# Rolling GpSimd's gather and scatter sequence of 32 experts into a loop, with column copies and another order

**Profile.** The page is one execution under the profiler, slowest core; times in us unless marked ns, Lnnn a source line. Parts: engine busy times, 40 slices in busy tenths (PEclk is TensorE's granted clock), DMA queues, the critical chain, the costliest instruction groups (busy, mean ns, idle before and its releaser), DMA issues.

```text
span 1761.9 us, 26050 instructions
## 1 busy us (share of the span) xinstructions
PE 1647.5 (94%) x9491; PEld 1471.9 (84%) x9491; DVE 1029.0 (58%) x1780; ACT 835.8 (47%) x1210; POOL 140.0 (8%) x163
## 2 busy tenths in 40 slices
PE   5999999999999999999999998599999999999960
PEld 4899899999998999999999886488888888888850
DVE  5322466665655332114224455688898989888847
ACT  5000355555555331113112222477778787778833
POOL 1100000000000100000000112101111111111000
PEclk9999999999999999999999999699999999999985
DMA  5242111111111311123113522799999999999907
GB/s 160 80 120 84 40 49 37 48 48 36 36 36 47 101 37 48 48 91 101 47 41 123 165 82 102 259 373 386 378 376 374 377 377 384 377 380 373 364 32 288
DMA packets 187892, 304.16 MB, mean 173 GB/s; under 512 B 29364, under 2 KB 91032, under 8 KB 187552
## 3 DMA queue, kind: packets, MB, share of 16 engines
q1 hardware_dynamic: 172688, 267.27, 43.1%
q0 software_dynamic: 15152, 36.18, 5.6%
HBM read 286.97 MB, written 35.19 MB: 183 GB/s over the span
## 4 chain that ended last, share of the span: by engine, by line
PE 92%; DVE 4%; DMA 2%; ACT 1%; issue 1%; POOLq 1%; SPq 0%; POOL 0%; ACTq 0%
PE bank L998 10%; PE bank L669 9%; PE bank L671 9%; PE bank L670 9%; PE bank L986 7%; PE bank L988 7%; PE bank L987 7%; PE bank L814 6%; PE bank L815 5%; PE bank L816 5%; PE bank L763 2%; PE bank L944 2%; PE bank L946 2%; PE bank L948 2%; PE bank L977 2%; PE bank L773 2%
## 5 line engine op out<-in xcount | busy, mean ns | idle before, releaser
L1803 DVE TENSOR_TENSOR e_lo<-e_raw,e_hi 128x2048 fp32r<-128x2048 f32 x192 | 434.2, 2289 | 67.2 <-ACT e_hi L1296 64.7
L1296 ACT ACTIVATE e_hi<-e_raw 128x2048 fp32r<-128x2048 f32 x192 | 366.1, 1926 | 59.3 <-PE bank L988 37.3
L986 PE MATMUL bank<-e_hi,xT_hi 128*128 128x512 f32 x512 | 206.0, 402 | 5.0 <-DVE xT_lo L1808 5.0
L1080 ACT ACTIVATE w_hi<-w_raw 128x1024 fp32r<-128x1024 f32 x68 | 71.7, 1054 | 285.5 <-PE bank L671 252.6
L669 PE MATMUL bank<-h_hi,w_hi 128*128 128x344 f32 x624 | 202.6, 325 | 1.1 <-DVE h_lo L1414 1.1
L988 PE MATMUL bank<-e_hi,xT_lo 128*128 128x512 f32 x512 | 202.9, 396 | 0.0
L987 PE MATMUL bank<-e_lo,xT_hi 128*128 128x512 f32 x512 | 202.6, 396 | 0.0
L670 PE MATMUL bank<-h_lo,w_hi 128*128 128x344 f32 x624 | 199.8, 320 | 0.0
L671 PE MATMUL bank<-h_hi,w_lo 128*128 128x344 f32 x624 | 199.7, 320 | 0.0
L814 PE MATMUL bank<-h_hi,w_hi 128*128 128x344 f32 x576 | 196.6, 341 | 2.0 <-DVE w_lo L1395 2.0
L815 PE MATMUL bank<-h_lo,w_hi 128*128 128x344 f32 x576 | 184.1, 320 | 0.0
(11 more groups left out here) (314 smaller groups left out, 3020.5 us busy)
## 6 DMA issues: line engine op xcount, KB each, us to landing
e_raw<-in_w_e_gate_dram SPq DMA_DIRECT2D x64, 1024.0 KB, 10.2
e_raw<-in_w_e_up_dram SPq DMA_DIRECT2D x64, 1024.0 KB, 11.0
e_raw<-in_w_e_down_dram SPq DMA_DIRECT2D x64, 1024.0 KB, 10.9
w_raw<-in_w_in_dram SPq DMA_DIRECT2D x104, 256.0 KB, 3.2
f_y<-expert_rows SPq DMA_DIRECT2D x16, 512.0 KB, 10.7
a_spill<-y_sb POOLq DMA_DIRECT2D x8, 516.0 KB, 2.9
a_raw<-a_spill SPq DMA_DIRECT2D x2, 2064.0 KB, 9.6
x_tok<-in_x_prompt_dram SPq DMA_DIRECT2D x4, 1024.0 KB, 10.7
```

The costliest lines, as they stand in the source:

```text
L986: pe.matmul(out, xT_hi[:, par, kk, :], wh, start=kk == 0, stop=False)
L1296: A.activation(e_hi[:, slot % 4, :], e_raw[slot][:, :], ACT.Copy).then_inc(e_hi_done, 1)
L1803: V.tensor_tensor(e_lo[slot][:, :], e_raw[slot][:, :], e_hi[:, slot % 4, :].bitcast(F32), ALU.subtract).then_inc(e_lo_done, 1)
```

**Starting point.**

| what | value |
|---|---|
| time, median of 3 | 1764.27 us (1763.4 to 1764.36) |
| profiled execution | 1763.4 us, span 1761.9 us |
| PE busy | 1647.5 us (94%) |
| DVE busy | 1029.0 us (58%) |
| ACT busy | 835.8 us (47%) |
| POOL busy | 140.0 us (8%) |
| chain that ended last | PE 92%, DVE 4%, DMA 2% |

**Task.**

```python
def hier_moe(h, w_rg, b_rg, w_re, b_re, w_gate, w_up, w_down):
    ...
    top_val, top_idx = lax.top_k(e_in, TOP_K)
    w_top = jax.nn.softmax(top_val, axis=-1) * p_grp[:, None]
    ...
    def run_block(args):
        xb, e = args
        return (jax.nn.silu(xb @ w_gate[e]) * (xb @ w_up[e])) @ w_down[e]

    ys = lax.map(run_block, (xs.reshape(n_blocks, MOE_BLOCK, D_MODEL), block_expert))
    ys = ys.reshape(-1, D_MODEL)[dest] * w_flat[order][:, None].astype(x.dtype)
    out = jnp.zeros((m, D_MODEL), x.dtype).at[t_s].add(ys)
```

**Change tried.** GpSimd's expert loop is written as a hardware loop of 15 passes over two experts, with the last two experts behind it. An indirect DMA in the loop takes its offsets from a fixed column: a small GpSimd copy brings the column of this expert from gidx to gcol, or from lst to scol, GpSimd waits on its own semaphore col_done for it, and a dummy operation (carry, one element a partition) follows in the loop. Each step e now waits until buffer e has been turned, gathers expert e+2, waits for the result of expert e and scatters it. The scatter of e thus stands directly behind the gather of e+2, and ahead of the gather of e+3.

```diff
--- before.py
+++ after.py
@@ -331,7 +331,7 @@
         silu_done, act_done = sem("silu_done"), sem("act_done")
         aT_psum, aT_hi_done, aT_lo_done = sem("aT_psum"), sem("aT_hi_done"), sem("aT_lo_done")
         xT_psum, xT_hi_done, xT_lo_done = sem("xT_psum"), sem("xT_hi_done"), sem("xT_lo_done")
-        final_step, y_stored, scattered = sem("final_step"), sem("y_stored"), sem("scattered")
+        final_step, y_stored, col_done, scattered = sem("final_step"), sem("y_stored"), sem("col_done"), sem("scattered")
         idle_ready, idled, v_free = sem("idle_ready"), sem("idled"), sem("v_free")
         gathered = [sem(f"gathered{i}") for i in range(2)]
         v_loaded, v_col, v_idx, v_gathered, v_xpsum, v_xT_done = (sem("v_loaded"), sem("v_col"), sem("v_idx"), sem("v_gathered"),
@@ -605,31 +605,52 @@
             pool.memset(idle_in[:, :], 0.0).then_inc(idle_ready, 1)
             pool.wait_ge(idle_ready, 2)
 
+            def gather(e, par, first):
+                if not first:
+                    pool.wait_ge(xT_psum, e - 1)
+                pool.tensor_copy(gcol[:, par:par + 1], gidx[:, bass.ds(e, 1)]).then_inc(col_done, 1)
+                return par
+
             def carry(k=0):
 
                 return pool.tensor_tensor(idle_out[:, k:k + 1], idle_in[:, :], idle_in[:, :], ALU.add)
 
-            def gather_rows(e):
-
-                pool.indirect_dma_start(out=xg[:, e % 2, :], out_offset=None, in_=xn_dram,
-                                        in_offset=bass.IndirectOffsetOnAxis(ap=gidx[:, e:e + 1], axis=0),
-                                        bounds_check=T - 1, oob_is_err=False).then_inc(gathered[e % 2], 16)
-
-            def scatter_rows(e):
-                pool.wait_ge(y_stored, e + 1)
-                pool.indirect_dma_start(out=y_dram, out_offset=bass.IndirectOffsetOnAxis(ap=lst[:, e:e + 1], axis=0),
+            def gather_rows(par):
+                pool.indirect_dma_start(out=xg[:, par, :], out_offset=None, in_=xn_dram,
+                                        in_offset=bass.IndirectOffsetOnAxis(ap=gcol[:, par:par + 1], axis=0),
+                                        bounds_check=T - 1, oob_is_err=False).then_inc(gathered[par], 16)
+
+            def scatter_rows():
+                pool.indirect_dma_start(out=y_dram, out_offset=bass.IndirectOffsetOnAxis(ap=scol[:, 0:1], axis=0),
                                         in_=y_out[:, :], in_offset=None, bounds_check=2 * T - 1, oob_is_err=False).then_inc(scattered, 16)
 
             for e in range(2):
+                gather(e, e, True)
+                pool.wait_ge(col_done, e + 1)
                 gather_rows(e)
-            for e in range(NE):
-                if e + 2 < NE:
-                    pool.wait_ge(xT_psum, e + 1)
-                    gather_rows(e + 2)
-                if e >= 2:
-                    scatter_rows(e - 2)
-            for e in range(NE - 2, NE):
-                scatter_rows(e)
+
+            def step_e(e, par, more):
+
+                if more:
+                    gather(e + 2, par, False)
+                    pool.wait_ge(col_done, e * 2 + 3)
+                    carry()
+                    gather_rows(par)
+                    pool.wait_ge(y_stored, e + 1)
+                    pool.tensor_copy(scol[:, 0:1], lst[:, bass.ds(e, 1)]).then_inc(col_done, 1)
+                    pool.wait_ge(col_done, e * 2 + 4)
+                    carry()
+                else:
+                    pool.wait_ge(y_stored, e + 1)
+                    pool.tensor_copy(scol[:, 0:1], lst[:, bass.ds(e, 1)]).then_inc(col_done, 1)
+                    pool.wait_ge(col_done, e + 33)
+                scatter_rows()
+
+            with pool.Fori(0, 15) as i:
+                for b in range(2):
+                    step_e(i * 2 + b, b, True)
+            step_e(30, 0, False)
+            step_e(31, 1, False)
             pool.wait_ge(scattered, 16 * NE)
 
 
```

**Effect.** The kernel now needs 5.0% more time.

| | before | after |
|---|---|---|
| time, median | 1764.03 us (1763.4 to 1764.36) | 1850.65 us (1848.5 to 1852.56) |
| ratio | | 1.0498, 95% interval 1.0464 to 1.0531 |
| span of the profiled execution | 1761.9 us | 1856.1 us |
| PE busy, same 9491 matmuls | 1647.5 us | 1671.0 us |
| PE waits for gathered rows | 9.1 us, once | 78.9 us, 30 times |

A forecast was written before the change was run, and what follows sets the result against it. TensorE was taken to bound the expert stage. Gathers 0.4 us late plus 0.5 us for queueing gave about 0.9 us stall for each of 29 gathers, 26 us; forecast 1790 us, range 1766 to 1826 us.

The forecast's parts named there:

- some 16 us: Expert stage before: the gather for expert e+3 was said to go out some 16 us before it is needed.
- Its sum: Stored result through scatter to gather landing: rows at 1206.1, wanted at 1205.69, 0.4 us late, plus 0.5 us estimated.
- the direction and the path: Expert stage: slower, chance 0.80, because the gather for e+3 now follows the result and scatter of e.
- the small GpSimd operations: GpSimd around the scatter: new column copy and dummy operation were said to add about 1.0 us per hop.
- each hop: GpSimd's column copy and dummy ahead of the scatter, then again ahead of the gather: about 1.0 us each time.
- 6.9 + 0.5: Gather's landing: 6.9 us median, plus 0.5 us estimated for queueing behind the scatter beside the weight stream.
- the first hop: Copy and dummy between stored result and scatter: about 1.0 us added, so the scatter starts at 1197.2.
- The strongest way to the other side: Small operations cost 0.3 us, landing stays 6.9 us, gather lands at 1204.7: no stall, about 1765 us; same-time chance 0.17.

**Why the prediction was wrong in size.**

**Main cause.** The change puts the gather of expert e+3 behind the scatter of expert e, so behind the stored result, which comes 10.3 us ahead of the turns that want the rows. Just behind that point VectorE runs two subtracts of 2.29 us with both inputs in SBUF. GpSimd's column copy, dummy operation or gather, if it starts while one of them runs, ends only behind it. With the subtract given one SBUF input, and nothing else touched, the changed kernel took 1779.8 instead of 1850.7 us (before: 1764.0); it then leaves the low part of the weights out of the result, while sizes, waits and matmuls stay. The hold-up thus carries 71 of the 86.6 us, the fall of the clock that it brings with it included.

Before, the gather had much more in hand. The one for the turns at 1205.69 is this, 34 us ahead:

```profile
1171.47 1.03 POOL L614 DMA_INDIRECT xg<-normed_rows,gidx  x1 [10.21 <-PE bank L977]
```

The prediction said some 16 us, one step too few. Its sum doesn't use that number.

**Right: the direction and the path.** The prediction said that the new order makes the gather depend on the stored result and come too late for TensorE, once a step. The 29 new waits for gathered rows show it. It also said that GpSimd's own instructions cost nothing by themselves: with loop, copies and dummies kept and the old order put back, the kernel took 1765.4 us.

**The step that failed: the small GpSimd operations.** It took 1.0 us for each hop of copy, wait and dummy, from a row in which GpSimd cleared a tile and VectorE was not running a subtract, and used it for both hops. In the changed kernel's own profile, for the step around 1190 us and as medians of the 29 steps:

| term, us | predicted | this step | median |
|---|---|---|---|
| result stored to scatter started | 1.8 | 1.26 (1181.13 to 1182.39) | 1.2 |
| scatter | 1.0 | 1.01 | 1.0 |
| scatter's end to gather's start | 1.0 | 4.25 (1183.40 to 1187.65) | 4.3 |
| gather's start to landing | 6.9 + 0.5 | 6.65 | 6.1 |
| in all | 11.2 | 13.2 | 12.7 |
| there was | 10.3 | 10.3 | 10.4 |
| stall | 0.9 | 2.85 | 2.4 |

The third row is the whole miss of the stall: the first hop was cheaper than predicted and the landing as well. The first hop falls at the end of a subtract and in VectorE's pause, the second into the next two subtracts. GpSimd being 8% busy, and the operations being 128x1, said nothing about how long they take. The rows to read for it were VectorE's in the same microseconds.

The kernel before had shown the hold-up once. Of its 32 gathers 31 took about 1.0 us and one 3.15 us. Two of them beside VectorE's subtract, first a usual one, then the slow one:

```profile
1189.38 1.02 POOL L614 DMA_INDIRECT xg<-normed_rows,gidx  x1 [10.19 <-PE bank L977]
1189.75 2.29 DVE L1803 TENSOR_TENSOR e_lo<-e_raw,e_hi 128x2048 fp32r<-128x2048 f32 x1
...
1243.64 2.29 DVE L1803 TENSOR_TENSOR e_lo<-e_raw,e_hi 128x2048 fp32r<-128x2048 f32 x1
1243.67 3.15 POOL L614 DMA_INDIRECT xg<-normed_rows,gidx  x1 [10.52 <-issue]
```

The usual one starts 0.37 us ahead of the subtract, the slow one 0.03 us behind its start. The Trainium skill, "SBUF — State Buffer", section "Who interferes with whom", says that a VectorE instruction with two SBUF inputs contends with a GpSimd instruction that reads SBUF, and that one with at most one SBUF input, outside the modes that take both ports, doesn't. This case's traces agree: 1.9 and 2.13 us with two inputs, 0.20 and 0.19 us with one.

**A term that was missing: the clock.** Behind some of TensorE's stalls the granted clock fell. Windows of the kernel after (us, busy us of PE, PEld, DVE, ACT and POOL, then the granted clock, the DMA share and GB/s), and the turns in the second one:

```profile
1310.00:1320.00 10.00, 9.83 (x45) 7.66 (x43) 8.26 (x5) 8.03 (x7) 6.28 (x5) 1.00 0.97 353
1320.00:1330.00 10.00, 7.41 (x30) 6.31 (x31) 5.42 (x5) 4.77 (x4) 0.00 (x0) 0.83 0.69 233
```

```profile
1322.59 1.97 PE L998 MATMUL bank<-tab,xg 128*128 128x128 f32 x8 [2.76 <-DMA xg<-normed_rows,gcol]
```

TensorE stood for 2.76 us, and the eight turns behind that took 1.97 instead of 1.09 us: part of this window ran at 1.2 GHz, not 2.4. It didn't follow every stall: around 1194 the turns took 1.09 us, and the clock from 1190 to 1200 was 1.00. From 1160 to 1795 it was 0.97 on average. In the kernel before it was 1.00 from 1160 to 1700, and so it was in this stage with the order alone (waits of 0.6 us a step) and with the gather's copy ahead of the scatter (0.75 us). Over the profiled execution PE was busy for 23.5 us more with the same matmuls. With the 69.5 us of new waits that makes 93.0 of the 94.2 us. Some 5 to 7 us of the 23.5 also appear where the clock didn't fall (the order alone: 1654.8 us busy; with the copy ahead: 1653.1), so an estimate of the clock's part is 17 us. The prediction had no such term. The Trainium skill, "TensorE: Matmul & The Clock Gate", section "HAM oscillation — how this bites in real kernels", tells of waits for a DMA behind which TensorE starts again at the half rate; the trace agrees for some of the stalls (1.97 us for the turns behind one, 1.09 behind another).

**The pieces.** Each time is a median, beside 1764 to 1765 us before:

| kernel | us |
|---|---|
| loop, copies and dummies, old order | 1765.4 |
| order alone, subtract with one SBUF input (low part left out) | 1771.3 |
| full change, subtract with one SBUF input (low part left out) | 1779.8 |
| order alone | 1785.7 |
| full change, gather's copy ahead of the scatter, no dummy behind it | 1794.6 |
| full change, subtract in halves | 1841.7 |
| full change | 1850.7 |

So the order without any hold-up costs 6 us. Its gather takes 8.2 us to land (median) instead of 6.9 and is there 10.3 us after the stored result, just when the turns want it. TensorE's visible waits for it are only 1.7 us in all; the other 5.6 us are busy time, mostly in the last matmul ahead of the turns and in the turns, which I read as waits too short to show. Copies and dummies at their free lengths add 9 us. The hold-up adds 14 us to the order alone (one wait a step) and 71 us to the full change (two waits a step).

**The strongest way to the other side** was that the hops cost 0.3 us and nothing stalls. Even with every hold-up taken away this didn't come about: 1779.8 us, as the rows then land 10.5 us (median) after the stored result, against the 10.3 us that are there.

**What stays open.** Cutting the subtract in halves shortened copy and dummy by 2.2 us but the path from stored result to landing only from 12.7 to 12.3 us (medians): the gather's issue then took 0.8 us more itself, and from its end to the landing it was 6.0 us instead of 5.0. Why the transfer is slower then isn't shown. Why the form written out without a loop fell to the half clock more often and waited longer (1880.7 us, one execution) isn't explained. Which stalls lower the clock wasn't tried. Nor was the one-input subtract tried in the kernel before; TensorE waits there for no gather but the first, so I expect nothing from it, but that isn't shown.

**What to carry to other kernels.**

Before moving a GpSimd operation, look at what VectorE runs at the moment where it will land: a subtract of 2.29 us with two SBUF inputs made a 0.2 us copy cost 2 us, and a chain of two small operations paid for two subtracts. Look at the longest of a group of equal operations too: the 3.15 us among gathers of 1.0 us was this hold-up. Keep a prefetch gather ahead of, not behind, the release that comes from results; here 33 us of lead hid a slow gather wholly, and 10 us didn't. Count a stall of TensorE as more than its length where the granted clock is seen to fall behind it.

**What the runs showed of the hardware that was not expected.**

- An indirect DMA issue on GpSimd, which reads its column of offsets from SBUF, is held up like a copy: 2.91 us when it starts inside the two-input subtract, 1.02 us inside the one-input form.
- What starts first wasn't delayed: in the changed kernel the scatter, which started 0.6 us ahead of the subtract, took 1.01 us, and before, gathers that started 0.13 to 0.47 us ahead of it took 1.0 us.
- VectorE doesn't pay: its undivided subtract took 2.28 to 2.30 us in every one of these cases.
- A held-up issue didn't move the landing by its full delay. With the order alone the issue took 1.9 us more under the two-input subtract than under the one-input form, and the landing came 0.5 us later (8.7 against 8.2 us from the gather's start, medians).
- Roughly, the later the gather's issue ends behind the scatter, the shorter it is from there to the landing (medians): 7.2 us where it ends 1.3 us behind the scatter's end (order alone, one SBUF input), 6.2 us at 2.0 (full change, one SBUF input), 5.8 us at 3.2 (order alone), 6.0 us at 4.0 (full change, subtract in halves), 5.0 us at 5.4 (full change). Before, far from any scatter, it is 5.9 us beside a fuller weight stream (360 GB/s against 306 in the stage).
